# Experts' down products: 128 tokens stationary in three fp32r products over 512 output columns, the other 32 tokens in four column groups

### Which function is being tuned?

```python
def swiglu(h, wg, wu, wd):
    return (jax.nn.silu(h @ wg) * (h @ wu)) @ wd

def moe_ffn(h, router_w, router_b, wg, wu, wd):
    ...
    gate = jnp.sum(jax.nn.one_hot(top_idx, N_EXPERTS, dtype=jnp.float32) * wts[..., None], axis=1)
    out = jnp.zeros_like(tok)
    for e in range(N_EXPERTS):
        out = out + gate[:, e:e + 1].astype(tok.dtype) * swiglu(tok, wg[e], wu[e], wd[e])
    return out.reshape(bsz, t_new, d)
```

### What does the change do?

The roles in the down product are swapped: the hidden rows are stationary, the weights move. For 128 of the 160 tokens the hidden rows and the weights are each split into an fp32r part and the fp32r rest (`hidH`, `hidL`; `highR`, and the rest written over the weights in their slot), and three fp32r products of 512 moving columns add up in PSUM, for 11 blocks of the hidden width times 2 halves of the output. The other 32 tokens take exact float32 products with 32 stationary columns, four of them for each hidden block, each over 256 output columns into its own 32 partitions of one PSUM bank. y comes out with tokens on the partitions, so the transposes and copies of y go. ScalarE makes the fp32r part of the weights and VectorE the rest. The down weights come in 6 blocks of whole rows instead of 8 blocks of 256 columns, there are 18 blocks through 9 slots, and a pass stores its y in 5 pieces. Some semaphores of the routing are merged into one.

```diff
-MBLK, MSLOT = 20, 10
+MAIN, REST = P, CAP - P
+MBLK, MSLOT = 18, 9
+DCOL = 512
+DUNITS = 2 * FB
+NHIGH, AHEAD = 8, 3
...
-        ysb = sb("ysb", [CH, 2, D], over="oT_second")
+        place["oT_second"] = (place["oT"][0] + 2 * D * 4, D * 4)
+        ysb = sb("ysb", [MAIN, D], over="oT_second")
+        pick = sb("pick", [P, TILES, CAP], over="oT_second")
+        place["oT_third"] = (place["oT"][0] + 3 * D * 4, D)
+        ysr = sb("ysr", [P, D // 4], over="oT_third")
...
-        hidE = over_gates("hidE", [P, FB, CAP])
-        pick = over_gates("pick", [P, TILES, CAP])
+        hidH = over_gates("hidH", [P, FB, MAIN], FR)
+        hidL = over_gates("hidL", [P, FB, MAIN], FR)
+        hidS = over_gates("hidS", [P, FB, REST])
+        hidX = over_gates("hidX", [P, 2, CAP])
...
+        highR = sb("highR", [P, NHIGH, DCOL], FR, over="hT")
         wslot = [slots[:, i, :] for i in range(NSLOT)] + [w_more[:, i, :] for i in range(4)] \
-            + [pp[:, :, :, :].rearrange("p a b n -> p (a b n)"), hT[:, :, :].rearrange("p k n -> p (k n)")[:, 0:SLOT]]
+            + [pp[:, :, :, :].rearrange("p a b n -> p (a b n)")]
+        wslotR = [slotsR[:, i, :] for i in range(NSLOT)] + [w_moreR[:, i, :] for i in range(4)] + [ppS[:, :]]
...
             if b >= GU:
-                return y_done, n * KD + 2 * ((b - GU) // 2) + 2
+                return dn_used, n * DUNITS + min(4 * (b - GU) + 4, DUNITS)
             return (g_done, u_done)[b % 2], n * FB + min(b - b % 2 + 2, FB)
+
+        def down_units(final):
+
+            if final:
+                return [(k, c) for c in range(2) for k in range(FB)]
+            return [(k, c) for k in range(FB) for c in range(2)]
+
+        def down_slot(k):
+
+            return (GU + k // 2) % MSLOT, (k % 2) * D
...
-                        q, f0, w = (b - GU) // 2, FLO * (b % 2), 256
-                        nk = FB - FLO if b % 2 else FLO
+                        f0, w = 2 * (b - GU), D
+                        nk = min(2, FB - f0)
                         src = t_in["moe_w_down"][0, ds(e, 1)].rearrange("e (f p) n -> p (e f) n", p=P)
-                        src = src[:, f0:f0 + nk, q * 256:(q + 1) * 256]
+                        src = src[:, f0:f0 + nk, :]
...
                         for g, ks in enumerate(((0, 1, 2), (3, 4, 5), (6, 7))):
+                            if g < 2:
+                                pe.wait_ge(e_hid, (n - 1) * FB + FB - 1)
                             for i, k in enumerate(ks):
                                 for c in range(2):
-                                    last = nc.tensor.transpose(ps[:, (6, 7, 5)[g], i * CAP + c * CH:i * CAP + (c + 1) * CH],
+                                    last = nc.tensor.transpose(ps[:, (1, 3, 7)[g], i * CAP + c * CH:i * CAP + (c + 1) * CH],
                                                                xg[:, c, k * P:(k + 1) * P], ident[0:CH, 0:CH])
                             last.then_inc(xgt_ready, 1)
...
+                        def rest_product(k):
+
+                            slot, at = down_slot(k)
+                            if k % 2 == 0:
+                                block_there(GU + k // 2)
+                            pe.wait_ge(hd_ready, n * FB + k + 1)
+                            for g in range(4):
+                                last = mm(ps[REST * g:REST * (g + 1), 6, 0:256], hidS[:, k, :],
+                                          wslot[slot][:, at + g * 256:at + (g + 1) * 256], start=(k == 0), stop=(k == FB - 1))
+                            last.then_inc(rest_done, 1)
...
+                            if f == FB - 1:
+                                for k in range(AHEAD):
+                                    rest_product(k)
...
-                        def to_tokens(d):
-
-                            pe.wait_ge(yT_ready, n * KD + d + 1)
-                            if d >= 2:
-                                pe.wait_ge(ysb_ready, n * KD + d - 1)
-                            for c in range(2):
-                                last = nc.tensor.transpose(ps[0:CH, 6 + d % 2, c * P:(c + 1) * P],
-                                                           yT[d % 2][:, c * CH:(c + 1) * CH], ident[:, :])
-                            last.then_inc(yt_done, 1)
-
-                        for d in range(KD):
-                            if d >= 2:
-                                pe.wait_ge(yT_ready, n * KD + d - 1)
-                            elif d == 1 and not final:
-                                pe.wait_ge(hg_ready, n * 3 + 6)
-                            for f in range(FB):
-                                b = GU + 2 * (d // 2) + (f >= FLO)
-                                if d % 2 == 0 and f in (0, FLO):
-                                    block_there(b)
-                                if d == 0 and f in (0, FB - 1):
-                                    pe.wait_ge(e_hid, n * FB + (FB - 1 if f == 0 else FB))
-                                c0 = (f - FLO * (f >= FLO)) * 256 + (d % 2) * P
-                                last = mm(ps[:, 4 + d % 2, 0:CAP], wslot[b % MSLOT][:, c0:c0 + P], hidE[:, f, :],
-                                          start=(f == 0), stop=(f == FB - 1))
-                            last.then_inc(y_done, 1)
-                            if d >= 1:
-                                to_tokens(d - 1)
-                        to_tokens(KD - 1)
+                        for u, (k, c) in enumerate(down_units(final)):
+                            if c == 0 and k + AHEAD < FB:
+                                rest_product(k + AHEAD)
+                            pe.wait_ge(dn_split, n * DUNITS + u + 1)
+                            slot, at = down_slot(k)
+                            wh, wl = highR[:, u % NHIGH, :], wslotR[slot][:, at + c * DCOL:at + (c + 1) * DCOL]
+                            for i, (h, w) in enumerate(((hidH, wh), (hidH, wl), (hidL, wh))):
+                                last = mm(ps[:, 4 + c, :], h[:, k, :], w, start=(k == i == 0), stop=(k == FB - 1 and i == 2))
+                            last.then_inc(dn_used, 1)
...
+                        def down_high(u):
+
+                            k, c = units[u]
+                            slot, at = down_slot(k)
+                            act.wait_ge(moe_full[slot], moe_landed(n, GU + k // 2))
+                            if u >= NHIGH:
+                                act.wait_ge(dn_used, n * DUNITS + u - NHIGH + 1)
+                            A(highR[:, u % NHIGH, :], wslot[slot][:, at + c * DCOL:at + (c + 1) * DCOL], ACT.Copy).then_inc(dn_high, 1)
...
+                            if FB - 3 <= f < FB - 1:
+                                for u in range(4 * (f - FB + 3), 4 * (f - FB + 4)):
+                                    down_high(u)
...
-                        for d in range(KD):
-                            act.wait_ge(yt_done, n * KD + d + 1)
-                            if d == 0:
-                                act.wait_ge(scratch_written, n * 16 + 16)
-                            A(ysb[:, :, d * P:(d + 1) * P], ps[0:CH, 6 + d % 2, 0:2 * P].rearrange("p (c n) -> p c n", c=2),
-                              ACT.Copy).then_inc(ysb_ready, 1)
+                        for u in range(NHIGH, DUNITS):
+                            down_high(u)
+                            if final and units[u - NHIGH // 2] == (FB - 1, 0):
+                                act.wait_ge(scratch_written, n * 80 + 16)
+                                act.wait_ge(dn_used, n * DUNITS + FB)
+                                A(ysb[:, 0:DCOL], ps[:, 4, :], ACT.Copy).then_inc(ysb_ready, 1)
                         if not final:
-                            act.wait_ge(ysb_ready, n * KD + KD)
-                            act.dma_start(ys[ds(n * CAP, CAP)].rearrange("(c p) n -> p c n", c=2), ysb[:, :, :])\
-                                .then_inc(scratch_written, 16)
+                            act.wait_ge(scratch_written, n * 80 + 16)
+                        for c in range(1 if final else 0, 2):
+                            act.wait_ge(dn_used, n * DUNITS + units.index((FB - 1, c)) + 1)
+                            A(ysb[:, c * DCOL:(c + 1) * DCOL], ps[:, 4 + c, :], ACT.Copy).then_inc(ysb_ready, 1)
+                        if not final:
+                            act.wait_ge(ysr_ready, n + 1)
+                            for g in range(4):
+                                act.dma_start(ys[ds(n * CAP + MAIN, REST)][:, g * 256:(g + 1) * 256], ysr[g * REST:(g + 1) * REST, :])\
+                                    .then_inc(scratch_written, 16)
+                            act.wait_ge(ysb_ready, n * 2 + 2)
+                            act.dma_start(ys[ds(n * CAP, MAIN)], ysb[:, :]).then_inc(scratch_written, 16)
...
-                        V.tensor_tensor(hidE[:, f, :], ps[:, 2 + f % 2, 0:CAP], sge[f % 2], ALU.mult).then_inc(e_hid, 1)
-
-                    def y_copy(n, d):
-                        dve.wait_ge(y_done, n * KD + d + 1)
```

(158 more changed lines are left out.)

### What does the profiler show before the change?

The page is one execution under the profiler, slowest core; times in us unless marked ns, Lnnn a source line. Parts: engine busy times, 40 slices in busy tenths (PEclk is TensorE's granted clock), DMA queues, the critical chain, the costliest instruction groups (busy, mean ns, idle before and its releaser), DMA issues.

```text
span 2269.0 us, 38649 instructions
## 1 busy us (share of the span) xinstructions
PE 2182.2 (96%) x16247; PEld 2033.5 (90%) x16249; DVE 781.4 (34%) x1693; ACT 564.1 (25%) x1108; POOL 263.1 (12%) x176
## 2 busy tenths in 40 slices
PE   5999999999999999999999999999999999999994
PEld 4888999777999999998889997789799999999994
DVE  4032942545443333332409615545300000000024
ACT  4223322331232222124233313312401110111001
POOL 1233432000000000003234420000200000000001
PEclk8999999979999999999999999889999999999997
DMA  8664221502332243124533210012877887788782
GB/s 295 230 240 143 75 93 38 191 1 76 96 102 82 77 112 93 58 83 164 200 110 103 92 57 15 1 45 73 292 210 239 269 261 219 238 269 263 219 268 95
DMA packets 309447, 328.28 MB, mean 145 GB/s; under 512 B 7550, under 2 KB 276492, under 8 KB 308764
## 3 DMA queue, kind: packets, MB, share of 16 engines
q1 hardware_dynamic: 302144, 303.41, 42.9%
q0 software_dynamic: 5632, 18.41, 2.5%
q10 hardware_dynamic: 1548, 4.71, 0.5%
HBM read 310.29 MB, written 26.16 MB: 148 GB/s over the span
## 4 chain that ended last, share of the span: by engine, by line
PE 92%; DVE 3%; DMA 2%; ACT 1%; issue 1%; POOL 0%; ACTq 0%; DVEq 0%; POOLq 0%; SPq 0%
PE ps L1381 17%; PE ps L1334 17%; PE ps L1024 16%; PE ps L972 11%; PE ps L1362 8%; PE ps L898 5%; PE ps L1185 3%; PE ps L1171 3%; PE ps L918 2%; PE ps L1149 2%; PE ps L1117 1%; PE ps L1311 1%; PE ps L1346 1%; PE ps L1092 1%; PE ps L867 1%
## 5 line engine op out<-in xcount | busy, mean ns | idle before, releaser
L1024 PE MATMUL ps<-hH,slotsR 128*128 128x272 f32 x1536 | 293.6, 291 | 2.1 <-ACT oT L1583 2.1
L1381 PE MATMUL ps<-hR,wR 128*128 128x272 f32 x2016 | 253.0, 288 | 1.8 <-DVE wR L2094 1.8
L1381 PEld LDWEIGHTS ps<-hR,wR 128*128 128x128 f32 x2016 | 252.7, 188 | 2.0 <-issue 2.0
L1024 PEld LDWEIGHTS ps<-hH,slotsR 128*128 128x128 f32 x1536 | 244.2, 190 | 2.7 <-issue 2.7
L1024 PE MATMUL ps<-hL,slotsR 128*128 128x272 f32 x768 | 223.2, 291 | 0.0
L972 PE MATMUL ps<-slotsR,hH 128*128 128x250 f32 (+1 forms) x720 | 201.9, 280 | 0.0
L972 PE MATMUL ps<-wz,hH 128*128 128x250 f32 (+1 forms) x680 | 195.0, 287 | 4.0 <-DVE hL L1801 4.0
L972 PE MATMUL ps<-wz,hL 128*128 128x250 f32 (+1 forms) x680 | 190.1, 280 | 0.0
L1334 PE MATMUL ps<-hg,slots 128*128 128x160 f32 x1280 | 177.3, 300 | 1.5 <-ACT hg L1679 0.6
L1334 PEld LDWEIGHTS ps<-hg,slots 128*128 128x128 f32 x1280 | 174.5, 190 | 3.5 <-issue 3.5
L2094 DVE TENSOR_TENSOR wR<-slots,wR 128x1024 fp32r<-128x1024 f32 (+1 forms) x76 | 82.4, 1085 | 245.9 <-ACT wR L1478 245.8
(11 more groups left out here) (371 smaller groups left out, 3436.6 us busy)
## 6 DMA issues: line engine op xcount, KB each, us to landing
slots<-in_w_in SPq DMA_DIRECT2D x24, 1024.0 KB, 5.2
slots<-in_ada_w SPq DMA_DIRECT2D x19, 1024.0 KB, 7.1
slots<-in_w_in SPq DMA_DIRECT2D x18, 1000.0 KB, 5.2
slots<-in_moe_w_gate SPq DMA_DIRECT2D x16, 1024.0 KB, 6.6
slots<-in_moe_w_up SPq DMA_DIRECT2D x16, 1024.0 KB, 8.1
w_more<-in_moe_w_gate SPq DMA_DIRECT2D x16, 1024.0 KB, 5.5
w_more<-in_moe_w_up SPq DMA_DIRECT2D x16, 1024.0 KB, 8.0
ada_x<-in_ada_w SPq DMA_DIRECT2D x15, 1024.0 KB, 7.3
```

The lines of the kernel that those rows point to most:

```text
L1024: last = mm(ps[:, 2 * out_pair + a, 0:HALF], w[:, c], r[:, n], start=(k == i == 0), stop=(k == KD - 1 and i == 2))
L1381: last = mm(ps[:, 2 * out_pair + h, 0:HALF], wR[:, buf, a, k * P:(k + 1) * P], rhs(k, b)[:, c], start=(first and k == 0 and i == 0), stop= ...
```

### How long did it take before?

| what | value |
|---|---|
| time, median of 3 runs (lowest to highest) | 2276.01 us (2269.85 to 2276.38) |
| span of the profiled execution | 2269.0 us |
| TensorE matmul busy over the span | 2182.2 us (96%) |
| VectorE, ScalarE busy over the span | 34%, 25% |
| chain that ended last: gate and up products (L1334), down products (L1362) | 17%, 8% of the span |
| 1960 to 2040 us: TensorE, VectorE, ScalarE busy | 79.66, 6.49, 9.32 of 80 us |
| 1960 to 2040 us: granted clock, DMA busy share, rate | 1.00, 0.76, 237 GB/s |
| 1880 to 1960 us: the same three | 1.00, 0.81, 247 GB/s |

### Did it help?

Change in run time: -1.3%.

| | before | after |
|---|---|---|
| time, median of 4 runs (lowest to highest) | 2273.91 us (2269.85 to 2276.38) | 2242.99 us (2239.58 to 2251.78) |
| span of the profiled execution | 2269.0 us | 2239.1 us |
| ratio, 95% interval | | 0.9873 [0.9854, 0.9891] |

What follows compares the result with a forecast made beforehand. TensorE was taken to bound the expert passes; a down part of 23.3 instead of 26.1 us saves 22 us in eight passes, plus perhaps 3 at the end, giving 2252 us, range 2222 to 2335.

Steps and rivals of the forecast that it cites:

- TensorE bounds the passes: Expert passes: they follow each other on TensorE's chain without a gap, 75.3 us each, of which only the 26.1 us down part changes.
- 66 fp32r products at an estimated 0.225 us, 14.9 us: Down part: 22 units of three 512-column fp32r products, 0.225 us each, judged from 272-column ones at 0.126 us, make 14.9 us.
- The 32-token products largely side by side, with a drained array on the way in and out, 0.77 us a block: Down part, last 32 tokens: 0.44 us a block side by side plus twice 0.16 us draining; 8.4 us a pass.
- 2.8 us saved a pass: Down part with its transposes: falls from 26.1 to 23.3 us in each pass, 22 us in eight passes.
- About 3 us at the end, because half of y leaves earlier: End of the kernel: perhaps 3 us more saved, where half of y leaves earlier.
- The split of the weights keeps up, no new wait for weights: Weight split: 12 us VectorE and 10 us ScalarE a pass; slightly higher weight rate, DMA engines about 0.8, no new wait.
- The strongest way to the other side: 32-token products: column groups run one after another, rest 19.2 us, down part 34.1, time about 2337 us; no separate chance given.
- The half-overlapped case: 32-token products: column groups only half overlapped because each group's second record waits for its first; no separate time or chance.

### Why was the prediction right, and which of its terms was mis-sized?

The forecast was 2252 us in a range from 2222 to 2335, with some 22 us saved in eight passes, perhaps 3 at the end, and a chance of 0.50 that the kernel would be faster at all; it took 2242.99 us against 2273.91, a ratio of 0.9873 [0.9854, 0.9891]. The mechanism was right; one term was mis-sized, and the reason given for the end was not the one that acted.

**Main cause.** The down products now put tokens on the partitions, so y needs no transposes and TensorE no longer stops at the end of each pass for the copy of the last block. A pass went from 75.44 to 71.97 us. With the transposes of y left out of the kernel before, its products, copies and stores kept, a pass took 72.87 us and the kernel 2246.97 us against 2271.57, so 2.57 of the 3.47 us a pass are theirs. The other 0.90 us is what the new products cost less than the old ones. That remainder stands on two conditions. With float32 products in place of the three fp32r ones, in the same new layout, the pass was 75.57 us and the kernel 2271.31 us against 2271.57, no faster than before. With the four column groups put into one, the kernel took 2357.95 us.

**TensorE bounds the passes: right.** It is busy 80.00 of 80 us (1960 to 2040 us) at a granted clock of 1.00 after the change, and its list of waits in the passes is empty.

**66 fp32r products at an estimated 0.225 us, 14.9 us: nearly.** By the chain they are spaced 0.231 us, 15.2 us a pass. From the 272-column products at 0.126 us, 512 columns come to 0.237 in straight proportion; the 0.225 was set below that without a row for it, and the measured spacing lies between.

**The 32-token products largely side by side, with a drained array on the way in and out, 0.77 us a block: right for a block that stands alone.** A block, the eight records of one hidden block, costs 0.43 us by itself, 0.14 us to go in and 0.20 to come back, 0.77 together; the estimate had 0.44 and twice 0.16. When blocks were inserted two at a time, a pass fell by 1.34 us for four changes of layout less, 0.34 each. So the price of a change is shown; that 0.32 had been taken for it from how long a record outlasts its spacing, which no row tied to such a change, makes the closeness in part luck. That the price is the array draining is not shown apart from other causes, but the trace fits it: the first weights behind a block are loaded only when their product starts, after 0.41 us without a load. The 0.43 us of a block and the late weight load agree with the Trainium skill, TensorEngine Tiling (Array Packing), Key Properties, which says that different tiles can work in parallel and that a change of tiling mode drains the engine. What was missed is that three of the eleven blocks stand together ahead of the last gate and up products and share one change: nine changes and not eleven, so 7.8 us a pass and not 8.4 (11 x 0.43 + 9 x 0.34).

**2.8 us saved a pass: too small, the term that was mis-sized.** It was 3.47. Of the difference 0.6 is the shared change of layout, and 0.27 is the head of the next pass, which the forecast did not count: gate and up used to take 48.08 us after the stop and take 47.81 without one, as the kernel before without its transposes shows. The slower fp32r spacing takes 0.4 back (66 x 0.006), and the old stretch was 26.25 us by the chain of a pass in the middle; the 26.1 was read from the last pass of the loop, which ends 0.14 us sooner.

**About 3 us at the end, because half of y leaves earlier: about right in size, but for another reason, so by luck.** The last pass and what follows gave 5.9 us, against 2.8 + 3. Half of y did not leave much earlier: TensorE was done with it 63.3 us into the last pass, where it had been 63.9 us. The second half did: the last transposes used to wait 3.13 us behind VectorE's adding of rows, and TensorE now leaves that half 70.9 us into the pass instead of 77.3. What follows takes 26.7 us, where it took 26.2.

**The split of the weights keeps up, no new wait for weights: right, but with a wrong price.** The estimate took half of 1085 and of 948 ns for 512 columns; they cost VectorE 688 and ScalarE 628 ns. Those means mixed pieces of 1024, 768 and 640 columns: 1024 alone take VectorE 1226 ns and 640 take 825, so half the columns cost more than half the time. In all, 22 units at 0.69 and 0.63 us are 15.1 us of VectorE and 13.8 of ScalarE a pass, where 12 and 10 had been forecast. TensorE did not feel it, since two units of products with a 32-token block take 2.16 us (0.57 + 1.59), two subtractions on VectorE 1.38 and two copies on ScalarE 1.26. The DMA engines moved 258 GB/s at a share of 0.79 in the window from 1960 to 2040 us, where it had been 237 at 0.76.

**The strongest way to the other side (column groups in sequence, about 2337 us): it did not happen,** and it was a real danger: made to run in sequence, they cost 1.73 us a block and the kernel took 2357.95 us. The 2337 was too low for that case, because its sum counted no change of layout: in that run a block alone took 1.84 us, 0.11 more than its 1.73, and the way back 0.20, so nine changes are 2.8 us a pass and 22 us in eight. The half-overlapped case did not happen either, because the first records of all four groups start within 0.04 us and the second ones follow 0.22 us later, so no group waits for another's second record.

### What carries over to other kernels?

Ask first on which axis the result comes out: swapping the stationary and the moving operand took away transposes and an end-of-pass stop that cost 2.57 us of 75.44, more than the cheaper arithmetic did. Count the leftover rows when such a swap is priced: with float32 throughout, the 128 tokens cost 22 x 0.86 = 18.9 us a pass, no more than four fifths of the old down products (19.2 of 23.95), but the 32 tokens cost 7.8, where a fifth is 4.8, and that ate the gain from the transposes. It took the fp32r products to win it back: a float32 product of 512 columns costs 0.86 / 0.69 = 1.24 times its three fp32r products. The leftover of 32 rows costs a quarter of its time in sequence when four output slices run in four column groups, but each trip to that layout and back costs 0.34 us here, so put such blocks together: two at a time took the kernel from 0.9873 to 0.9832 of the time before.

### What did the runs show of the hardware that was not expected?

A float32 product appears as two records, and with four column groups the records are not run pair after pair: four start within 0.04 us, the other four end 0.22 us behind them. So four groups of 256 float32 columns cost 0.43 us where one after another they cost 1.73, the full factor of four. The Trainium skill, TensorEngine Tiling (Array Packing), Theoretical Speedup, gives up to four times for a dimension of 32 or less; the trace agrees, with the change of layout to be paid beside it.
